# Wide expert jobs: a part of the weight splitting on GpSimd, and four row widths in a looped first layer

**Trace summary.** The page is one execution under the profiler, slowest core; times in us unless marked ns, Lnnn a source line. Parts: engine busy times, 40 slices in busy tenths (PEclk is TensorE's granted clock), DMA queues, the critical chain, the costliest instruction groups (busy, mean ns, idle before and its releaser), DMA issues.

```text
span 2729.5 us, 44688 instructions
## 1 busy us (share of the span) xinstructions
PE 2580.6 (95%) x15140; PEld 2171.9 (80%) x15141; DVE 1582.0 (58%) x2809; ACT 1138.4 (42%) x1847; POOL 318.0 (12%) x327
## 2 busy tenths in 40 slices
PE   7899988987999896999999999999999999999995
PEld 3356655556888784888888999999999999999994
DVE  5555545676222456777777888884454455445444
ACT  2043424444111333555555766663333333333333
POOL 1000000000000124111111111112111111112211
PEclk9999989999999997999999999999999999999997
DMA  5000010002111374976666788889999999999994
GB/s 146 1 10 6 16 32 16 1 0 63 50 47 51 139 161 99 324 223 215 215 214 211 225 258 262 251 264 302 347 341 341 342 344 340 343 343 335 343 347 162
DMA packets 424968, 527.46 MB, mean 193 GB/s; under 512 B 28116, under 2 KB 334808, under 8 KB 424856
## 3 DMA queue, kind: packets, MB, share of 16 engines
q1 hardware_dynamic: 403816, 464.31, 52.5%
q0 software_dynamic: 20032, 62.11, 9.6%
q10 hardware_dynamic: 1040, 0.00, 0.0%
HBM read 482.23 MB, written 44.14 MB: 193 GB/s over the span
## 4 chain that ended last, share of the span: by engine, by line
PE 59%; DVE 1%; DMA 0%; issue 0%; ACT 0%; SPq 0%; POOLq 0%; POOL 0%; DVEq 0%; ACTq 0%
PE banks L2141 22%; PE banks L2202 17%; PE banks L2153 12%; PE banks L2154 7%; PE banks L2125 1%; DVE arena L2553 0%; DMA arena<-acc_rows 0%; DMA acc_rows<-arena,rows 0%; DVE parts L2409 0%; DVE parts L2392 0%; SPq L2060 0%; ACT arena L2381 0%; ACT parts L2283 0%; ACT arena L2344 0%; DVE stat L2551 0%
## 5 line engine op out<-in xcount | busy, mean ns | idle before, releaser
L2141 PEld LDWEIGHTS banks<-arena,arena 128*128 128x128 f32 x5376 | 603.5, 192 | 1.6
L2141 PE MATMUL banks<-arena,arena 128*128 128x128 f32 x5376 | 603.6, 275 | 0.0
L2153 PE MATMUL banks<-parts 128*128 128x512 f32 (+1 forms) x1536 | 499.8, 370 | 8.3 <-issue 8.3
L2202 PE MATMUL banks<-parts 128*128 128x512 f32 x2064 | 479.5, 391 | 0.0
L2202 PEld LDWEIGHTS banks<-parts 128*128 128x128 f32 x2064 | 384.2, 188 | 78.7
L2154 PE MATMUL banks<-parts 128*128 128x256 f32 x1536 | 431.3, 281 | 0.0
L2405 DVE TENSOR_TENSOR parts<-arena,parts 128x1024 fp32r<-128x1024 f32 x264 | 314.5, 1222 | 57.4 <-ACT parts L2276 57.2
L2153 PEld LDWEIGHTS banks<-parts 128*128 128x128 f32 x1536 | 289.8, 189 | 45.3 <-issue 8.5
L2154 PEld LDWEIGHTS banks<-parts 128*128 128x128 f32 x1536 | 290.6, 189 | 0.4
L2438 DVE TENSOR_SCALAR arena<-banks,arena 128x128 f32<-128x128 f32 x336 | 101.9, 345 | 317.5 <-PE banks L2141 313.8
L2409 DVE TENSOR_TENSOR parts<-arena,parts 128x1024 fp32r<-128x1024 f32 x192 | 233.5, 1221 | 82.1 <-ACT parts L2283 80.1
(11 more groups left out here) (334 smaller groups left out, 3468.9 us busy)
## 6 DMA issues: line engine op xcount, KB each, us to landing
arena<-in_w SPq DMA_DIRECT2D x264, 1024.0 KB, 7.9
arena<-in_w SPq DMA_DIRECT2D x66, 2048.0 KB, 12.8
arena<-in_x SPq DMA_DIRECT2D x16, 512.0 KB, 8.9
merge_raw<-in_w_in SPq DMA_DIRECT2D x32, 256.0 KB, 2.9
arena<-in_w_in SPq DMA_DIRECT2D x11, 512.0 KB, 5.6
h_rows<-arena POOLq DMA_DIRECT2D x10, 512.0 KB, 8.0
acc_rows<-arena SPq DMA_DIRECT2D x8, 512.0 KB, 4.9
arena<-acc_rows SPq DMA_DIRECT2D x8, 512.0 KB, 7.4
```

The source lines that it names most:

```text
L2141: last = nc.tensor.matmul(bank(g, 2 * (c % 2) + s)[:, a * JOB:a * JOB + P], w1[c][:, s, k, a * P:(a + 1) * P], xt[:, k, 0:P], start=(k == ...
L2153: nc.tensor.matmul(sums[:, :, 0:rows], first_part[p][:, 0, k, :], x_both[:, :, k, 0:rows], start=(k == 0), stop=(k == KT - 1))
L2202: last = nc.tensor.matmul(bank(g, 2 * c + h), x[:, f, h * P:(h + 1) * P], second_part(q, wide)[:, y, a, :], start=(f == 0 and x is act_hi ...
```

**Old kernel.**

| what | value |
|---|---|
| median of three runs | 2729.73 us (2728.46 to 2730.55) |
| the profiled execution, its time and its span | 2732.16 us, span 2729.5 us |
| TensorE matmul busy | 2580.6 us (95%) |
| VectorE busy / ScalarE busy / GpSimd busy | 1582.0 / 1138.4 / 318.0 us |
| first layer of wide jobs: matmuls of 512 / of 384 columns (128 in a job of its width) | 768 / 768 |
| first layer of narrow jobs: matmuls (256 in a job) | 5376 |
| wide jobs on TensorE, first to last instruction | about 1087 to 1848 us |

**Task.**

```python
def clamped_swiglu(hcat):
    glu, lin = hcat[..., :D_EXPERT], hcat[..., D_EXPERT:]
    glu = jnp.minimum(glu, SWIGLU_LIMIT)
    lin = jnp.clip(lin, -SWIGLU_LIMIT, SWIGLU_LIMIT)
    return glu * jax.nn.sigmoid(SWIGLU_ALPHA * glu) * (lin + 1.0)
...
def expert_block(args):
    xb, e = args
    act = clamped_swiglu(xb @ w1[e] + b1[e])     # 1024 -> 2 x 1024
    return act @ w2[e] + b2[e]                   # 1024 -> 1024
```

**Modification.** The low parts of w2 in wide jobs are subtracted by GpSimd, between the gather of the next job's rows and the scatter of its own; VectorE keeps those of w1 and those of narrow jobs. The first layer of a wide job is a loop of two passes of two quarters each, with the row width (256, 224, 192 or 160) chosen once in front of it. The semaphore that counts activated quarters starts two higher, so that both passes wait in the same form.

```diff
--- before.py
+++ after.py
@@ -57,6 +57,7 @@
 JOB = 256
 JH = JOB // P
 MID = 192
+STEP = 32
 LIST = SEQ
 EXTRA_JOBS = SEQ * TOP_K // JOB
 JOBS = EXPERTS + EXTRA_JOBS
@@ -2105,6 +2106,14 @@
                     find_rows(n + 1, 2 * n + 2)
                     by_halves(n + 1, lambda halves: gather_rows(g, io, pool, halves))
                     load_entries(n + 2)
+                    count = pool.value_load(g.job_count[0:1, bass.ds(n, 1)], min_val=0, max_val=SEQ)
+                    with pool.If(count > P):
+                        for q in range(W2_PIECES):
+                            pool.wait_ge(w_hi_ready, 8 * n + (q + 1))
+                            part = second_part(q, True)
+                            nc.gpsimd.tensor_tensor(part[:, 1], piece_of(q), part[:, 0], ALU.subtract).then_inc(w_lo_ready, 1)
+                    with pool.Else():
+                        pool.nop()
                     pool.wait_ge(yg_dve, 3 * n + 6)
                     pool.wait_ge(yg_act, 2 * n + 4)
                     nc.gpsimd.tensor_copy(rows_out, ent.bitcast(I32)[:, bass.ds(n, 1), :, 0]).then_inc(rows_known, 1)
@@ -2142,20 +2151,24 @@
                                                 xt[:, k, 0:P], start=(k == 0), stop=(k == KT - 1))
                 last.then_inc(made, 1)
 
-            def first_wide(n, c, s, rows):
-                for a in range(2):
-                    p = 4 * c + 2 * s + a
-                    pe.wait_ge(v_lo_ready.sem, W1_PIECES * n + (v_lo_ready.count + p + 1))
-                    if c == 0:
-                        bank_free(n, 2 * s + a)
-                    sums = wide_sums(c, s, a)
-                    for k in range(KT):
-                        nc.tensor.matmul(sums[:, :, 0:rows], first_part[p][:, 0, k, :], x_both[:, :, k, 0:rows], start=(k == 0), stop=(k == KT - 1))
-                        last = nc.tensor.matmul(sums[:, 0, :], first_part[p][:, 1, k, :], x_hi[:, k, :], start=False, stop=(k == KT - 1),
-                                                skip_group_check=rows < JOB or k == KT - 1)
-                    if a == 0:
-                        last.then_inc(slot_used.sem, 1)
-                last.then_inc(made, 1)
+            def first_wide(n, rows):
+                with pe.Fori(0, 2) as pair:
+                    for c in range(2):
+                        pe.wait_ge(act_ready, 4 * n + 2 * pair + (c + 1))
+                        for s in range(2):
+                            for a in range(2):
+                                p = 4 * c + 2 * s + a
+                                pe.wait_ge(v_lo_ready.sem, W1_PIECES * n + 8 * pair + (v_lo_ready.count + p + 1))
+                                if c == 0:
+                                    bank_free(n, p)
+                                sums = wide_sums(c, s, a)
+                                for k in range(KT):
+                                    nc.tensor.matmul(sums[:, :, 0:rows], first_part[p][:, 0, k, :], x_both[:, :, k, 0:rows], start=(k == 0), stop=(k == KT - 1))
+                                    last = nc.tensor.matmul(sums[:, 0, :], first_part[p][:, 1, k, :], x_hi[:, k, :], start=False, stop=(k == KT - 1),
+                                                            skip_group_check=rows < JOB or k == KT - 1)
+                                if a == 0:
+                                    last.then_inc(slot_used.sem, 1)
+                            last.then_inc(made, 1)
 
             def turn_next(n, next_count):
                 pe.wait_ge(gathered, 32 * n + 64)
@@ -2167,20 +2180,26 @@
             def job(n, wide, count, next_count):
                 pe.wait_ge(xt_dve, 2 * n + 2)
                 pe.wait_ge(xt_act, 4 * n + 4)
-                for c in range(4):
-                    pe.wait_ge(g.w_in[c], 32 * n + 32)
-                    if c >= 2:
-                        pe.wait_ge(act_ready, 4 * n + (c - 1))
-                    for s in range(2):
-                        if not wide:
+                if wide:
+                    with pe.If(count > MID):
+                        with pe.If(count > MID + STEP):
+                            first_wide(n, JOB)
+                        with pe.Else():
+                            first_wide(n, MID + STEP)
+                    with pe.Else():
+                        with pe.If(count > MID - STEP):
+                            first_wide(n, MID)
+                        with pe.Else():
+                            first_wide(n, MID - STEP)
+                else:
+                    for c in range(4):
+                        pe.wait_ge(g.w_in[c], 32 * n + 32)
+                        if c >= 2:
+                            pe.wait_ge(act_ready, 4 * n + (c + 1))
+                        for s in range(2):
                             if c < 2:
                                 bank_free(n, 2 * c + s)
                             first_narrow(n, c, s)
-                            continue
-                        with pe.If(count > MID):
-                            first_wide(n, c, s, JOB)
-                        with pe.Else():
-                            first_wide(n, c, s, MID)
 
                 if not wide:
                     turn_next(n, next_count)
@@ -2313,7 +2332,7 @@
                         split(4 * c + 6)
                         take_low(c, 1)
                         split(4 * c + 7)
-                    act.wait_ge(act_ready, 4 * n + (c + 1))
+                    act.wait_ge(act_ready, 4 * n + (c + 3))
                     nc.scalar.activation(act_hi[:, 2 * c:2 * c + 2, 0:w], act_t[:, 2 * c:2 * c + 2, 0:w], ACT.Copy).then_inc(act_hi_ready, 1)
                     if not wide and c < 3:
                         high(n, 2 * c, False)
@@ -2412,8 +2431,6 @@
                 def split(i):
                     if i < W1_PIECES:
                         first_low(n, i)
-                    else:
-                        low(n, i - W1_PIECES, True)
 
                 w = JOB if wide else P
                 if wide:
@@ -2477,16 +2494,15 @@
                         low(n, 2 * c, False)
                         low(n, 2 * c + 1, False)
                 if wide:
-                    for q in range(4, 6):
-                        low(n, q, wide)
                     with dve.If(next_count > P):
                         take_x(n + 1, True)
                     with dve.Else():
                         take_x(n + 1, False)
                 else:
                     take_x(n + 1, False)
-                for q in range(6, 8):
-                    low(n, q, wide)
+                if not wide:
+                    for q in range(6, 8):
+                        low(n, q, wide)
                 def next_low():
                     with dve.If(next_count > P):
                         for p in range(3):
@@ -2528,6 +2544,7 @@
                     dve.sem_inc(low_added.sem, 2)
 
             dve.sem_inc(yg_dve, 3)
+            dve.sem_inc(act_ready, 2)
             first_low(0, 0)
             take_x(0, True)
             for p in range(1, 3):
```

**Estimate beforehand.** TensorE was taken to bound the wide jobs, VectorE those of 160 rows. Savings of 3 x 3.8 + 3.5 x 2 = 18 us, less some 3 us, gave 2714 us (2701 to 2729, 8 chances in 10).

**Outcome.** The kernel now needs 0.66% more time.

The changed kernel takes 2748.92 us (2747.0 to 2749.75, four runs) beside 2730.14 us before: a ratio of 1.0066, 95% interval [1.0054, 1.0078]. It is slower by 18.8 us.

What follows compares the result with a forecast made beforehand.

Steps and rivals of the forecast that it cites:

- TensorE sets the pace in the wide jobs: Wide jobs: TensorE is busy for all of a 60 us stretch, so only fewer streamed columns can shorten them.
- Taking low parts from VectorE saves nothing by itself, and GpSimd has only to keep up: Second layer's low parts (1.23 us each on VectorE): GpSimd, estimated 2.3 us, must match TensorE's piece every 2.28 or 2.74 us.
- The rival that was named: Wide jobs: GpSimd needs about 3.5 us a piece, TensorE waits some 5 us a job, near 2770 us; slower: chance 0.10.
- How many jobs get narrower: Wide jobs, six of each width: three fall from 256 to 224 rows, three or four from 192 to 160.
- What narrower jobs are worth: First layer of wide jobs: 3.8 us saved at 224 rows, 2 us at 160, where VectorE becomes the limit.
- The loop's jump and later handovers: First-layer loop of wide jobs: its jump and later handovers cost some 3 us of the gain.

**Why the prediction was wrong.**

The forecast was 2714 us, faster than the 2730.14 us before; the kernel took 2748.92 us, 18.8 us more than before. The main cause: GpSimd's subtractions, put beside VectorE's activation of the fourth quarter, make VectorE wait, and in jobs of at most 192 rows VectorE has no time to give, so that TensorE waits for the activation: 10.4 us in the six jobs, and none before. With GpSimd's part alone the kernel took 20.4 us longer (ratio 1.0075 [1.0058, 1.0091]); with the loop and the widths alone it stayed where it was (0.9995 [0.9986, 1.0005]); and with GpSimd making only the four pieces that don't meet the fourth quarter it stayed there too (0.9999 [0.9989, 1.0008], with the loop and the widths in it).

- **TensorE sets the pace in the wide jobs.** True of the kernel before, and still true of jobs of 256 and 224 rows. In those of 192 rows it held with little to spare: there, VectorE's round of a quarter took 9.2 us beside TensorE's 9.4. The forecast saw these two numbers and used them for the 160-row jobs alone.
- **Taking low parts from VectorE saves nothing by itself, and GpSimd has only to keep up.** This is the step that failed. It treated the two engines as independent and asked only whether GpSimd delivers in time. It does: about 2.4 us a piece, and TensorE waited 1.6 us in all for GpSimd's pieces. But VectorE's product of 512 columns rose from 0.69 to 2.69 us where GpSimd ran, its limit from 0.43 to 1.65 us. In one fourth quarter that adds 5.4 us: 0.75 + 1.42 + 1.22 + 2.00. The three subtractions of 1.22 us that VectorE no longer makes there give back only a part. The activation then came 8.1 us after the second layer began (1599.92 to 1608.01), before 5.9 us (1598.56 to 1604.50), and TensorE, which needs it after three pieces (7.0 us), stood for 1.5 us in each such job. With the slower transposes behind that stop (1.96 us in place of 1.75) and waits of 0.6 to 0.7 us a job for low parts of w1, which VectorE makes too, a 192-row job went from 57.6 to 60.1 us.
- **How VectorE waits.** An instruction of VectorE that meets a running GpSimd subtraction ends 0.3 to 0.5 us after it, however long it has been waiting: four subtractions ended at about 1598.25, 1600.8, 1603.6 and 1606.1 us, and VectorE's four instructions at 1598.54, 1601.34, 1603.88 and 1606.68. With the subtraction cut into four, each 0.8 us, the mean excess of the last product fell from 0.50 to 0.08 us. Both fit an engine that is held until the other's instruction ends, and not one that gets half the rate: at half the rate the product of 0.69 us would have ended within some 1.4 us (an estimate, twice 0.69), and it took 2.69. The wait seems to go both ways: the last three of the four subtractions, which began beside an instruction of VectorE, took 2.58, 2.85 and 2.58 us, the first 2.40. VectorE's additions with one operand in PSUM were not held (477 ns, before 478), nor were ScalarE's high parts of w1 (1053 ns, as before). The Trainium skill says this on the page "SBUF — State Buffer", section "Who interferes with whom": a VectorE instruction with two SBUF inputs, or in a two-port mode, contends with a GpSimd instruction that reads SBUF for a shared pair of ports, and whichever comes first has it for the whole instruction. The trace agrees: the products, with two SBUF inputs, went from 0.69 to 2.11 and 2.69 us, the additions with one stayed at 477 ns. The forecast used GpSimd's own price and left this rule out.
- **The rival that was named**, GpSimd at 3.5 us a piece and TensorE waiting for it, had the right side and the wrong mechanism. Only with the subtractions cut into four did a part of it come true: at 3.2 us a piece TensorE waited 14.9 us for GpSimd in all, not 5 us in each job, and the kernel took 2759.5 us. The estimate from the Trainium skill's GPSIMD Engine Reference, section 3.1 Elementwise (2.3 us, half of its 4497 ns for twice the columns), was good: the shortest subtraction took 2.35 us, the median 2.41.
- **How many jobs get narrower.** Taken as three and three or four; it was two and two. The profile before could not tell.
- **What narrower jobs are worth.** At 224 rows 3.3 and 3.9 us were measured, 3.8 forecast; the first of the two jobs had a stop of 1.0 us at its second layer. At 160 rows VectorE was the limit, as forecast, but the gain with the loop and the widths alone was 0.7 and 0.3 us, not 2. So the widths gave some 8 us, not 18.
- **The loop's jump and later handovers.** Taken as 3 us. In all four kernels with the loop TensorE stopped for 3.8 to 3.9 us at the first wide job's second layer and ran slowly behind it (36 matmuls in 10.7 to 11.1 us in place of 8.2), once; in the kernel with GpSimd's part alone it did not. By the second job the kernel after was 6.1 us behind, 0.7 of which it had before the first wide job; the other 5.4 us eat most of the widths' gain. What TensorE waits for in that stop the profile doesn't show, and it wasn't tried.

**What to carry to other kernels.**

Work moved from one engine to another is free only if the two don't share a way to the data: look at which instructions of the relieved engine will run beside the new ones, and whether their inputs all lie in SBUF. An average (VectorE 58% busy) hides where there is no room; compare the engines' rounds in the stage, here 9.2 against 9.4 us, before counting on either. If GpSimd must take a part, give it the pieces whose time VectorE has to spare: four of the eight cost 0.7 us in a 192-row job and nothing that could be told from noise in the whole time, all eight cost 20 us. Neither made the kernel faster.

**What the runs showed of the hardware.**

A stop of TensorE can cost more than its length. After the 3.8 us stop in the first wide job the granted clock of the kernel after was 0.50, the level of 1.2 GHz, for 3 us and 0.76 over the next 4, and 36 matmuls took 10.74 us in place of 8.22. In the kernel with GpSimd's part alone, the transposes of one job took 3.58 us in place of 1.96 after a stop of 2.1 us, with the clock at 0.58 in that stretch. Not every stop does it: after one of 2.1 us in the next job, too, the transposes took 1.96 us and the clock stood at 1.00. Windows, the kernel after first, then the kernel with GpSimd's part alone:

```profile
1140.00:1143.00 3.00, 3.00 (x7) 2.42 (x8) 2.30 (x2) 0.63 (x1) 1.40 (x1) 0.50 1.09 348
```

```profile
1608.00:1612.10 4.10, 3.56 (x17) 3.57 (x18) 1.71 (x5) 3.79 (x8) 3.57 (x2) 0.58 0.99 373
...
1670.00:1674.00 4.00, 3.45 (x24) 3.18 (x25) 2.01 (x6) 4.00 (x10) 3.46 (x2) 1.00 1.02 383
```

A GpSimd subtraction also costs something that doesn't shrink with its columns: 256 columns took a median of 737 ns and 1024 columns 2407 ns, so that cutting it in four added 0.5 us a piece by the medians (four times 737, less 2407), and 0.7 us by the means.
